# A decoder layer on eight cores: PSUM in two rings, a sample step in three parts, prompt heads as one sequence

### What does this kernel compute?

```python
z = h @ w_in                                   # h: input scaled and shifted by c
q = rms_norm(q_lat) @ w_uq ; q_rope, k_rope rotated ; c_kv = rms_norm(kv_lat)
u = c_g * v_c ; conv = b_g * conv3(u)          # short gated convolution
# prompt: k, v = c_kv @ w_ukv, causal softmax attention, 8 heads of 96 (values 64)
# sample: attention on the cached latent rows, page by page:
def step(carry, pid):
    m, l, acc = carry
    s = scores(cache_kv_latent[pid], cache_k_rope[pid])
    m_new = max(m, max(s)); corr = exp(m - m_new); p = exp(s - m_new)
    acc = acc * corr + p @ c; l = l * corr + sum(p)
m = sigmoid(g_a) * (o @ w_oa) + sigmoid(g_c) * (conv @ w_oc)
x = layer_norm(ALPHA * x + g1 * (m @ w_o))
y = layer_norm(ALPHA * x + g2 * ((silu(h2 @ w_ff1) * (h2 @ w_ff3)) @ w_ff2))
```

### Which lines change?

It splits the eight PSUM banks anew: three pairs for the ring, and two single banks in a ring of their own for the narrow groups listed in `SMALL`; during the prompt's attention one of the two single banks is the only accumulator of the heads, and the narrow groups have the other one. A unit of the samples is woven in three parts (rows; transposed weights; next scores and values), at 19 places for each slice of the projections instead of 10 and at every block of attention; 60 units go among the projections and 76 among attention. The prompt's 64 heads run as one sequence over all slices: row maxima are taken two heads ahead, their transpose and copy happen in the middle of the head before, and the values of a block are multiplied two blocks after its scores. K and V are stored so that each head is loaded by itself, and loads of the second sequence begin head by head. The samples' correction factor is computed after the exponential of the scores, from the negated maxima.

```diff
     pair = [es.enter_context(nc.psum_tensor(f"ps_pair{i}", [128, 1024], F32)) for i in range(3)]
-    acc = [es.enter_context(nc.psum_tensor(f"ps_acc{i}", [128, 512], F32)) for i in range(2)]
-    bank_out = [sem(f"bank_out{i}") for i in range(6)]
+    one = [es.enter_context(nc.psum_tensor(f"ps_one{i}", [128, 512], F32)) for i in range(2)]
+    acc = one[1]
+    bank_out = [sem(f"bank_out{i}") for i in range(8)]
     ps_full = sem("ps_full")
-    ring_at = [0]
+    ring_at, small_at, small = [0], [0], [6, 7]
...
-        return (0, 3, 7, 9) if nt == TS else ()
+        return (2, 3, 5, 7, 8, 9, 11, 12) if nt == TS else ()
...
+    def chunks_at(j, i):
+        if j + 2 >= len(heads):
+            return []
+        cs, n = chunks_of((heads[j + 2][0] - 1) % NST), last_block(j) + 1
+        return [(t, d) for c, (t, d) in enumerate(cs) if c * n // len(cs) == i]
+
+    def maxrow_at(j):
+        return (last_block(j) + 1) // 2
...
-    def attention_yields(p):
-        return len(chunks_of((p - 1) % NST)) // 2 + 2 * NH
-
-    N_HALF = 2 * NUNIT
-    H_PROJ = N_HALF // 2
-    Y_PROJ = 10 * NS
-    Y_ATT = sum(attention_yields(p) for p in range(1, NS + 1))
...
+    N_THIRD = 3 * NUNIT
+    H_PROJ = 3 * (NUNIT * 60 // 136)
+    Y_PROJ = 19 * NS
+    Y_ATT = 6 + len(blks)
...
+    SMALL = ("krT", "qb", "mr", "xr", "pt", "pv", "ol", "h2T")
...
         def open1(*k):
-            b = ring_at[0] % 6
-            ring_at[0] += 1
+            if k[0] in SMALL:
+                b = small[small_at[0] % len(small)]
+                small_at[0] += 1
+            else:
+                b = ring_at[0] % 6
+                ring_at[0] += 1
...
-            conv(0)
-            conv(1)
-            yield
-            conv(2)
-            yield
+                yield
+            for j in range(3):
...
-            if not p:
+            if p:
+                yield
+            else:
...
-
-            h.wait_ge(q_ld[p % 2], 16 * ((p + 1) // 2))
-            h.wait_ge(kv_ld[si], 32 * ((p - 1) // NST + 1))
-            h.wait_ge(kv_ones, 16)
-            for i, (t, d) in enumerate(chunks):
-                rowmax(0, t, d)
-                if i % 2:
-                    yield
-            for hh in range(NH):
-                todo = list(chunks) if hh + 1 < NH else []
-                for t, d in todo[0:2]:
-                    rowmax(hh + 1, t, d)
-                yield
-                maxrow(hh)
-                for t, d in todo[2:3]:
-                    rowmax(hh + 1, t, d)
-                todo = todo[3:]
-                nblk = len(blocks)
-                share = -(-len(todo) // nblk)
-                for i in range(nblk):
-                    if i == nblk // 2:
-                        yield
-                    scores(hh, i)
-                    for t, d in todo[i * share:(i + 1) * share]:
-                        rowmax(hh + 1, t, d)
-                    if i:
-                        values(hh, i - 1)
-                values(hh, nblk - 1)
...
+        def values(k):
+            j, i = blks[k]
+            p, hh = heads[j]
+            k0 = 4 * ((p - 1) % NST)
+            if i == 0:
+                h.wait_ge(v_ld[hh], 16 * ((p - 1) // NST + 1))
+                if j:
+                    h.wait_ge(o_rdy, j)
+            h.wait_ge(*freed("st", k))
+            for kt, q0, off in blocks_of((p - 1) % NST)[i]:
+                for t in range(q0 // 128, TS):
+                    m = h.matmul(acc[:, t * 65:(t + 1) * 65], PTb[k % 3][:, off + t * 128 - q0:off + (t + 1) * 128 - q0], V[:, hh, kt, :],
+                                 start=kt == 0 and t == 0, stop=kt == k0 + t, skip_group_check=True)
+            m.then_inc(pv_done, 1)
...
+        def attention():
+            for _ in range(4):
+                yield
+            h.wait_ge(kv_ones, 16)
+            for j in range(2):
+                for t, d in chunks_of(0):
+                    rowmax(j, t, d)
+                yield
+            maxrow(0)
+            for k in range(len(blks) + 2):
+                if k < len(blks):
+                    j, i = blks[k]
+                    scores(k)
+                    for t, d in chunks_at(j, i):
+                        rowmax(j + 2, t, d)
+                    if i == maxrow_at(j) and j + 1 < len(heads):
+                        maxrow(j + 1)
+                if k >= 2:
+                    values(k - 2)
+                if k >= 3 and blks[k - 3] == ((j3 := blks[k - 3][0]), last_block(j3)) and heads[j3][1] == NH - 1:
+                    out_transposes(heads[j3][0])
+                if k < len(blks):
+                    yield
+            out_transposes(NS)
...
-        def half(k):
-            i = k // 2
-            if k % 2 == 0:
+
+        def third(k):
+            i = k // 3
+            if k % 3 == 1:
+                sample_weights(i)
+            elif k % 3 == 0:
                 if i + 1 < NUNIT:
                     sample_pages(i + 1)
             else:
-                sample_weights(i)
                 if i + 1 < NUNIT:
                     sample_scores(i + 1)
                 sample_values(i)
...
-        weave((y for p in range(1, NS + 1) for y in proj(p)), half, 0, H_PROJ, Y_PROJ)
-        weave((y for p in range(1, NS + 1) for y in attention(p)), half, H_PROJ, N_HALF, Y_ATT)
+        weave((y for p in range(1, NS + 1) for y in proj(p)), third, 0, H_PROJ, Y_PROJ)
+        h.wait_ge(*last_out[7])
+        small.remove(7)
+        weave(attention(), third, H_PROJ, N_THIRD, Y_ATT)
+        small.append(7)
+        last_out[7] = None
...
+            if p > 2 and hh == 0:
+                h.wait_ge(pv_done, pv_val(p - 2, NH - 1))
+            after()
+            out(h.copy(out=qT[p % 2][QKH:QKH + 2, hh, :], in_=bank_bf("mr", j)[QKH:QKH + 2, 0:SW]), "mr", j)
+
+        def attention():
+            for _ in range(6):
...
+                src = dbl("st", k) if len(blk) > 1 else bank("st", k)
+                out(h.activation(out=PTb[k % 3][:, 0:w], in_=src[:, 0:w], func=AF.Exp, scale=SCALE), "st", k)
+                if i == maxrow_at(j) and j + 1 < len(heads):
+                    maxrow(j + 1)
+                yield
 
         def sample_weights(i):
             pr, k = unit(i)
             par = i % 2
             W = TOK * 128 if k else 128
             h.wait_ge(s_negm, i + 1)
-            if k:
-                after()
-                up(h.activation(out=sm_c[par][:, :], in_=sm_m[1 - par][:, :], func=AF.Exp, bias=sm_n[par][:, 0:1], scale=SCALE), act_step)
             if i >= 1:
                 h.wait_ge(*full("pt", i - 1))
             after()
...
 
...
+        def normalise_head(j):
+            p, hh = heads[j]
+            a = acc[:, 0:TS * 65].rearrange("p (t e) -> p t e", e=65)
+            h.wait_ge(pv_done, pv_val(p, hh))
+            after()
+            up(h.reciprocal(out=rl[hh % 2][:], in_=a[:, :, 64:65]))
...
+        def attention():
+            for _ in range(4):
+                yield
+            for j in range(2):
+                for t, d in chunks_of(0):
+                    rowmax(j, t, d)
+                maxrow(j)
+                yield
+            for k in range(len(blks) + 2):
+                if k < len(blks):
+                    j, i = blks[k]
+                    for t, d in chunks_at(j, i):
+                        rowmax(j + 2, t, d)
+                    if i == last_block(j) and j + 2 < len(heads):
+                        maxrow(j + 2)
+                if k >= 3 and blks[k - 3] == ((j3 := blks[k - 3][0]), last_block(j3)) and heads[j3][1] == NH - 1:
+                    out_copy(heads[j3][0])
+                if k >= 2 and blks[k - 2] == ((j2 := blks[k - 2][0]), last_block(j2)):
+                    normalise_head(j2)
+                if k < len(blks):
+                    yield
...
-                up(h.tensor_tensor(out=sm_m[par][:, :], in0=smx[:, :], in1=sm_m[1 - par][:, :], op=ALU.max))
+                up(h.scalar_tensor_tensor(out=sm_n[par][:, :], in0=smx[:, :], scalar=-SCALE, in1=sm_n[1 - par][:, :], op0=ALU.mult, op1=ALU.min), s_negm)
...
-                h.dma_start(out=V_d[b, :, pos // 128:pos // 128 + TS, :], in_=Vst[:].rearrange("p t h e -> p t (h e)")).then_inc(v_st, 16)
+                h.dma_start(out=V_d[b, :, :, pos // 128 * 65:(pos // 128 + TS) * 65], in_=Vst[:].rearrange("p h t e -> p h (t e)")).then_inc(v_st, 16)
...
+        def k_load(b, hh):
+            h.dma_start(out=Kt[0:QKH, hh, :], in_=K_d[b, :, hh, :]).then_inc(k_ld[hh], 16)
+
+        def v_load(b, hh):
+            h.dma_start(out=V[:, hh].rearrange("p t e -> p (t e)"), in_=V_d[b, :, hh, :]).then_inc(v_ld[hh], 16)
+
+        h.dma_start(out=Kt[QKH:QKH + 2].rearrange("p h k -> p (h k)"), in_=ones_d).then_inc(kv_ones, 16)
+        q_load(1)
+        k_load(0, 0)
+        for hh in range(NH):
+            if hh + 1 < NH:
+                k_load(0, hh + 1)
+            v_load(0, hh)
...
+            if p % NST == 0 and p < NS:
+                for hh in range(NH):
```

(171 more changed lines are left out.)

182 lines of the change are left out of this document (40 added, 142 removed).

### What does the profiler show before the change?

The page is one execution under the profiler, slowest core; times in us unless marked ns, Lnnn a source line. Parts: engine busy times, 40 slices in busy tenths (PEclk is TensorE's granted clock), DMA queues, the critical chain, the costliest instruction groups (busy, mean ns, idle before and its releaser), DMA issues.

```text
span 4184.5 us, 72037 instructions; the slowest of 8 cores (4152.6 to 4184.5 us)
## 1 busy us (share of the span) xinstructions
PE 3179.0 (76%) x24952; PEld 1829.5 (44%) x24952; DVE 2021.5 (48%) x3173; ACT 1275.0 (30%) x1762; POOL 503.2 (12%) x434
## 2 busy tenths in 40 slices
PE   1567777777747776766777776888873999999997
PEld 0345555545535444445444443433342444444444
DVE  0245555655535455544555553766673233333333
ACT  0144444444423343433334441223221111111111
POOL 1001111111111101001100001323234000000000
PEclk9899999999977888878878888999886999999999
DMA  9567666765585424254332317232327411111111
GB/s 164 140 113 138 136 141 139 152 142 125 112 157 104 94 46 79 47 100 90 71 69 50 62 24 152 93 119 87 119 82 153 82 51 51 51 56 51 41 51 39
DMA packets 182174, 394.66 MB, mean 94 GB/s; under 512 B 57666, under 2 KB 98754, under 8 KB 177218
## 3 DMA queue, kind: packets, MB, share of 16 engines
q0 software_dynamic: 71520, 194.93, 27.9%
q1 hardware_dynamic: 110308, 195.12, 15.2%
HBM read 496.27 MB, written 88.63 MB: 140 GB/s over the span
## 4 chain that ended last, share of the span: by engine, by line
PE 58%; issue 11%; DVE 10%; ACT 9%; DMA 8%; POOL 2%; another core or an unknown queue 1%; DVEq 1%; SPq 0%; ACTq 0%; POOLq 0%
PE ps_pair L369 29%; PE ps_pair L693 7%; PE ps_pair L561 6%; ACT sb_XT L916 3%; ACT sb_PTb L893 3%; PE ps_pair L594 3%; DMA sb_Xb<-pool,sb_ptT 3%; DVE sb_smx L1237 3%; PE ps_pair L487 3%; PE ps_pair L466 2%; PE ps_acc L500 2%; DVE sb_mx L1179 1%; PE ps_pair L598 1%; POOL sb_h L1539 1%; ACT sb_Ps L907 1%
## 5 line engine op out<-in xcount | busy, mean ns | idle before, releaser
L369 PE MATMUL ps_pair<-sb_h2Tb,sb_w_f 128*128 128x512 bf16 (+1 forms) x3168 | 634.1, 363 | 37.6 <-DMA sb_h2Tb<-h2T_d 29.3
L1501 POOL DMA_INDIRECT sb_Xb<-pool,sb_ptT x256 | 241.6, 944 | 1975.0 <-PE ps_pair L619 646.9
L369 PEld LDWEIGHTS ps_pair<-sb_h2Tb,sb_w_f 128*128 128x128 bf16 x3168 | 297.8, 99 | 372.7 <-issue 41.3
L561 PE MATMUL ps_pair<-sb_ident,sb_Xb 128*128 128x128 bf16 x4096 | 315.3, 244 | 101.6 <-ACT sb_Ps L907 37.6
L916 ACT COPY sb_XT<-ps_pair 128x2048 bf16<-128x2048 bf16 x128 | 239.0, 1867 | 417.9 <-PE ps_pair L561 392.8
L561 PEld LDWEIGHTS ps_pair<-sb_ident,sb_Xb 128*128 128x128 bf16 x4096 | 288.6, 111 | 131.5 <-issue 126.4
L996 ACT ACTIVATE sb_SIL<-ps_pair 128x512 f32<-128x512 f32 (+1 forms) x198 | 111.2, 562 | 756.1 <-PE ps_pair L369 752.4
L487 PE MATMUL ps_pair<-sb_qT,sb_Kt 98*128 98x512 bf16 (+3 forms) x640 | 220.1, 419 | 159.5 <-ACT sb_qT L882 123.6
L1018 DVE TENSOR_TENSOR sb_aT<-sb_SIL,ps_pair 128x512 bf16<-128x512 f32 (+1 forms) x198 | 126.9, 643 | 440.4 <-ACT sb_SIL L996 440.1
L893 ACT ACTIVATE sb_PTb<-ps_pair 128x1024 bf16<-128x1024 f32 x320 | 278.7, 896 | 182.5 <-PE ps_pair L487 85.2
L1179 DVE TENSOR_REDUCE sb_mx<-ps_pair 128x1 f32<-128x1024 f32 (+7 forms) x256 | 247.9, 988 | 174.7 <-PE ps_pair L468 73.4
(11 more groups left out here) (205 smaller groups left out, 4508.2 us busy)
## 6 DMA issues: line engine op xcount, KB each, us to landing
sb_w_f<-w_ff POOLq DMA_DIRECT2D x33, 512.0 KB, 50.6
x_d<-sb_X SPq DMA_DIRECT2D x33, 512.0 KB, 2.9
sb_RB<-x_d SPq DMA_DIRECT2D x33, 512.0 KB, 3.4
sb_xr<-xpT SPq DMA_DIRECT2D x64, 256.0 KB
sb_R<-xp SPq DMA_DIRECT2D x32, 512.0 KB, 4.3
yp<-sb_RB SPq DMA_DIRECT2D x32, 512.0 KB, 2.7
sb_wada<-w_ada POOLq DMA_DIRECT2D x24, 512.0 KB, 28.4
h2T_d<-sb_h2T SPq DMA_DIRECT2D x33, 256.0 KB, 4.5
```

Of the source, the lines that this page charges most:

```text
L369: m = h.matmul(o, lhs(kc), rhs(kc), start=kc == 0, stop=kc == KC - 1)
L561: m = h.transpose(o[:, (kc * TOK + j) * 128:(kc * TOK + j + 1) * 128], X[:, j * KVL + kc * 128:j * KVL + (kc + 1) * 128], ident[:])
L1501: h.indirect_dma_start(out=Xb[m % NXB][:, :], out_offset=None, in_=pool_d[g][:, :], in_offset=bass.IndirectOffsetOnAxis(ap=ptT[0:NPG, 2 * ...
```

### How long did it take before?

| | us |
|---|---|
| median of 3 runs (lowest to highest) | 4190.98 (4186.35 to 4192.08) |
| profiled execution, its own time | 4186.05 |
| its span on the slowest core | 4184.5 |
| TensorE matmul busy | 3179.0 (76%) |
| VectorE busy | 2021.5 (48%) |
| ScalarE busy | 1275.0 (30%) |
| GpSimd busy | 503.2 (12%) |

### What did the forecast say?

TensorE's order was taken to bound projections and attention, though TensorE is far from full there. 4191 us less 208 us of idle time and 65 us by the clock gave about 3918 us; predicted 3920 us, between 3760 and 4130 us.

### What happened to the run time?

The kernel now needs 8.1% less time.

| | before | after |
|---|---|---|
| median (lowest to highest), us | 4188.66 (4179.8 to 4192.08) | 3851.47 (3845.9 to 4111.91) |
| ratio after to before, 95% interval | | 0.9186 (0.9166 to 0.9207) |
| span of the profiled execution, us | 4184.5 | 3852.0 |

The kernel became 337 us faster.

The account below looks back on a forecast made before the run.

Parts of the forecast that it names:

- The direction and the path: Projections and attention: faster (0.83), because the order of TensorE's work bounds both, with 648 us of idle time.
- The idle time: Projections and attention: of 347 us of named TensorE waits (150 and 197 us), 60% goes, 208 us.
- The clock: Attention: with fewer gaps TensorE's clock rises from 0.82 to 0.88, shortening 950 us of busy time by 65 us.
- The rival: Attention: one narrow bank and one accumulator cause 292 eviction waits of 1.27 us, 370 us, ending near 4290 us; slower 0.14.
- the eight units: Units of the samples moved between projections and attention: they change the sum of work by nothing.
- the forecast for the projections: Projections: 150 us of TensorE waits for copied weights, exponential, copied rows and the K and V load, 60% taken.

### Why was the prediction right, and where its sizes were off?

**The main cause.** TensorE waits less and is clocked higher in attention, because the prompt's heads run as one sequence with shorter gaps at a head's border, and because narrow PSUM groups no longer take turns with wide ones. With the sequence alone undone (the heads in slices again, each with its own fill and drain) the changed kernel took 4037.8 us instead of 3849.4 us (188 us), with PSUM alone put back (one ring of six banks for groups of either width, two accumulators) 3984.0 us (135 us), and with both 4127.9 us (278 us of the 337 us gained). The order of the heads is thus the larger of two causes, and some 45 us are won by either of them alone.

**The direction and the path** were right. The prediction saw the order of TensorE's work bounding the projections and attention, with 648 us of idle time there, and forecast 3920 us in a range of 3760 to 4130 us; 3851.47 us was measured. The projections went from 987 to 884 us and attention from 1328 to 1099 us, the stages behind lost 2.5 us.

**The idle time came out near its size, partly by luck.** The prediction took off 208 us, 60% of 347 us of named waits (for qT, for the exponentials, for the samples' copies, for the load of K and V). Idle time fell by 55 us among the projections and 143 us in attention, 198 us in all (a few dozen matmuls are missing from the records among the projections after, 49 by the count of weight loads, some 18 us at 0.37 us each, which would make it 216 us). The wait of the scores for qT fell from 123.6 to 6.9 us and that of the values for the exponential from 69.4 to 1.5 us, as forecast. But 69 of attention's 143 us come back with PSUM alone put back, a part of the change from which the forecast took no gain, and the wait for the samples' exponential did not shrink: over both stages, added over all lines that wait for it, it went from 116 to 142 us. And the rows of waits didn't tell what each remedy is worth: with the transpose of a head's maxima alone put back to that head's start (the late transpose) TensorE waited 27.6 us for qT and 71.6 us for the narrow bank, and the kernel lost 68 us; with a block's values one block behind its scores instead of two it lost 24 us; with the values of a head's last blocks run at once at its end (the head is drained) 38 us.

**The clock was the term that was mis-sized.** The prediction expected 0.88 in attention, worth 65 us. The clock went from 0.82 to 0.93, and the busy time of the two stages together, which hold the same work before and after, from 1651 to 1517 us: 134 us, or 116 us with the missing records. A rise of the clock was expected from "fewer gaps", but its size was read off the projections' clock (0.94 there) as if the clock followed the share of busy time. What the runs showed is that gaps at heads' borders cost twice. With the drain and the late transpose put back together attention's idle time rose by 45 us only, but its busy time by 72 us at a clock of 0.87, where the drain alone made it 18 us longer and the late transpose alone 24.5 us. The trace's record of the granted clock shows where it falls (slowest core): in attention before, TensorE stood at the lower level for 471 of 1328 us, in 79 stretches, 44 of which began between 2 us before and 4 us after a head's first scores; after the change it was 160 of 1099 us, in 40 stretches, 10 of them there. In the kernel before, a border looks like this (matmuls of TensorE in order of time; start, busy time, instruction, and in brackets the idle time before it):

```profile
2210.71 0.60 PE L466 MATMUL ps_pair<-sb_Kt,sb_qT 96*128 96x512 bf16 x2
2213.39 0.59 PE L487 MATMUL ps_pair<-sb_qT,sb_Kt 98*128 98x512 bf16 x2 [2.08 <-ACT sb_qT L882]
...
2215.50 0.59 PE L466 MATMUL ps_pair<-sb_Kt,sb_qT 96*128 96x512 bf16 x2 [0.92 <-ACT sb_PTb L893]
...
2216.27 1.04 PE L487 MATMUL ps_pair<-sb_qT,sb_Kt 98*128 98x512 bf16 x2
...
2217.99 1.04 PE L487 MATMUL ps_pair<-sb_qT,sb_Kt 98*128 98x512 bf16 x2
```

After a wait of 2.08 us for qT and one of 0.92 us, the same two matmuls of 512 columns take 1.04 us instead of 0.59 us: from 2216.06 to 2219.47 us TensorE is at the lower of its two levels (1.2 instead of 2.4 GHz), for the work that follows the gaps. The Trainium skill, TensorE: Matmul & The Clock Gate, section "Part 1: The HAM clock gate", says that a clock gate follows how busy the engine has been recently and names these two levels; this trace agrees (1.04 against 0.59 us).

**The rival was the wrong way round.** The strongest way to a slower kernel was that one narrow bank and one accumulator make 292 waits of 1.27 us, 370 us. In attention after the change the groups of the narrow bank and of the accumulator wait for an eviction mainly in four rows, 30.7 us together: 14.9 us (the samples' transposed weights behind the copy into qT), 6.9 us (values behind the accumulator), 5.1 and 3.8 us (the maxima's transpose). Among the projections, where the narrow groups have two banks, such waits come to 49.9 us. The split itself was not credited with any gain, and is worth 135 us, 92 in attention and 37 before it: in attention TensorE waited 204 us for the samples' wide groups to be emptied with one mixed ring, 131 us with the wide groups in a ring of their own, and most of it sat at the product for row maxima (157.0 against 31.1 us). That a narrow group takes a wide one's place in a ring where wide groups begin at even banks, so that a pair comes round sooner, is read from the code; the runs show only where the wait sat and that it went.

**The three parts and the eight units.** The three parts of the samples' step, which carried most of the forecast for the projections, are worth 26 us: in two parts the wait for the copied weights came back with 73.8 us among the projections, and attention was no longer. Of the 103 us that the projections lost, 27 us come back with two parts and 37 us with PSUM as before; the rest was not traced to a part of the change. With sequence and PSUM both put back the kernel stayed 1.5% (about 60 us) under the one before, for the parts, their places, the shift of eight units and the loads by head together; the last three were not tried alone. K and V by head made one wait at attention's start 18.9 us instead of 31.7 us (47.0 us in two before).

**What stays open.** Of the sequence's 188 us, 128 us come back when the drain, the late transpose and the nearer values are put back together. The other 60 us are known by difference only: they hold maxima two heads ahead and over the ends of slices, and the spreading of their products over all blocks of a head, and no run took one of these alone.

### What carries over to other kernels?

Where an in-order engine has 30% idle time in a stage, look at the borders of the loop (here the heads) before its inside: run all passes as one sequence, so that the next pass's first work stands between the last work and its consumer. Keep PSUM groups of different width in rings of their own, even if each then has fewer banks. And count a gap at a border on TensorE twice, once as idle time and once at the clock that follows it, read from the busy time of the same work in both traces.

### What was not expected of the hardware?

Two waits put back together cost more busy time than their sum, through the clock: attention ran at 0.92 with a head drained at its end, at 0.91 with the late transpose, at 0.87 with both (72 us of busy time more, against 18 and 24.5 us), and at 0.83 with the heads in slices. And more idle time need not mean a lower clock: with PSUM put back attention had 319 us of idle time in 1191 us at 0.92, with the heads in slices 322 us in 1284 us at 0.83. The trace's record of the granted clock shows a difference in place: with PSUM put back 11 of 52 stretches at the lower level began between 2 us before and 4 us after a head's first scores, with the heads in slices 35 of 79. So it was the gaps at the heads' starts, and not idle time as such, that went with the low clock; why these and not the others, the runs do not show.
